# Two-stretch gMLP/conformer trunk on eight cores: the order of affine and gate, of the u blocks, of a table load and of the first loads

## The chip, the cores and the metric

One Trainium2 chip with eight cores, all running the same program on their own share of the frames. The metric is the device time of one execution, in microseconds, taken on the slowest core. An execution is one launch of the whole trunk.

## The reference

Four layers, each `x += mixer(rmsnorm(x)); x += swiglu(rmsnorm(x))`, then a final rmsnorm; the model width is 1024. Layers 0 and 2 use the spatial-gating mixer (SGU), layers 1 and 3 a convolution module, which the change doesn't touch. The SGU, cut to what matters:

```python
def sgu_mixer(h, w_in, b_in, ln_g, ln_b, w_s, b_s, w_out, b_out):
    z = jax.nn.gelu(h @ w_in + b_in)                  # (B, T, 6144)
    u, v = z[..., :3072], z[..., 3072:]
    v = layer_norm(v, ln_g, ln_b)                     # over the 3072 channels
    ws = (w_s * tril)[:, :L, :L]                      # 4 heads, chunks of L = 128 frames
    mixed = einsum('hij,bcjhd->bcihd', ws, vc) + b_s  # mixes the frames of a chunk
    y = (u * mixed) @ w_out + b_out
    return y, v
```

## The kernel before, in words

**Frames.** A core has 2240 frames (columns), done in two stretches one after the other (`st` 0 and 1, 1152 and 1088 columns), each through all four layers. A stretch is cut into three tiles of 384 columns (the last of stretch 1 has 320, 64 of them in pieces of 32). x lies in SBUF as `xA` (channels on partitions), its normalised form as `hA`. So there are four SGUs: stretch 0 layer 0 and 2, stretch 1 layer 0 and 2; in the code `l` is 0 or 1.

**Programs.** Each engine has its program written out by hand (`prog_pe`, `prog_act`, `prog_dve`, `prog_pool`, `prog_sp`); each runs its list in order, and semaphores with counts join them (`e.wait_ge(*c_x.at(key))`). A wait stops everything behind it on its engine. Eight PSUM banks go round: `wait_bank` waits until the reader of the group eight before has freed its bank.

**Norm.** For a tile: ACT squares eight pieces (`act_square`, L625), PE sums them with a matrix of ones (`pe_stats`, L407), ACT takes logarithm and exponential (`act_rstd`, L637 and L641; the gelu needs another table, so a load stands between), and DVE writes eight pieces of `hA` (`dve_h`, L858).

**SGU, v.** `pe_sgu` first makes v: six widths `nb` of 512 channels by nine or ten chunks of up to 128 frames, each a block of eight matmuls (L429). DVE adds the bias into one of three `VT` buffers (L887), ACT takes the gelu into `VN` (L676), DVE takes statistics two blocks later (L953, L958). `v_order` sets the order: in layer 0 widths 0 and 1 go tile by tile, since x arrives tile by tile (tile 0 width 0, tile 0 width 1, tile 1 width 0, ...), then widths 2 to 5 over all chunks. The sums of tile 1's and tile 2's norm stand after the fourth block of the tile before (`i == 3`). After the first block of width 2 stands a row sum (`pe_rowsum`, L452). When all statistics are there, ACT takes logarithm and exponential of the variance (L688, L691), and DVE scales `VN` (L903).

**SGU, mixing and projection.** `SGU_ORDER` writes out PE's order over 24 blocks of 128 channels, four heads of six: u blocks (`pe_u`, L464: 24 matmuls; ACT's gelu L705 into `UG`, which holds eight blocks), mixes (`pe_mix`, L475) and after each head its projection (`pe_wo`, L489: 144 matmuls that read six `UG` blocks). Four u blocks come first, then mixes and u blocks in turn, but for mix 4 and mix 21, which no u block follows. For each mix and tile, DVE scales and shifts it out of PSUM into `FT[4 or 5]` (the affine, L926), then multiplies into `UG` (the gate, L936), one tile after the other; the gate waits for the affine's semaphore. In stretch 1 DVE handles the sample rows of v in between (`dve_sample`). The last head's projection goes tile by tile, the others channel block by channel block.

**Queues.** POOL issues all weights into a ring of three slots (`ring_load`, L1226), each when the slot's last reader is done. In the very first SGU, widths 1 and 2 wait until x's tiles 1 and 2 have landed. SP issues x (`sp_x`, two DMAs a tile), the biases of v (`sp_bias`), the constants, the convolution's shuffles and the outputs. At the start SP issues x tile 0, parameters, bias 0, x tile 1, bias 1, x tile 2 and the constants without a wait. Between the stretches it issues `sp_x(1, 0..2)`, each half behind the final norm of its tile, and then the six outputs of stretch 0. Chunk 6 of stretch 1 may be written only when the outputs of tiles 0 and 2 have left (`wait_y`), u only when tile 1's have.

Of the kernel before, what the change touches and what calls it, by code (L numbers as in the profile page):

```python
# [8 lines left out]
AF = mybir.ActivationFunctionType  # L9
# [4 lines left out]
KC = 8  # L14
# [18 lines left out]
NSLOT = 3  # L33
# [74 lines left out]
def build_program():  # L108
# [32 lines left out]
    with ExitStack() as es:  # L141
# [135 lines left out]

        def tiles_of(st):
# [36 lines left out]

        SGU_ORDER = []
        _u = 4
        SGU_ORDER += [("u", dc) for dc in range(_u)]
        for _hd in range(4):
            for _mc in range(6):  # L320
                SGU_ORDER.append(("mix", 6 * _hd + _mc))
                if _u < min(24, 6 * _hd + NUG) and (6 * _hd + _mc) not in (4, 21):
                    SGU_ORDER.append(("u", _u))
                    _u += 1
# [8 lines left out]
        def v_order(l, chunks):  # L333
# [80 lines left out]
        def pe_sgu(e, st, layer, t_v, tiles):  # L414
# [5 lines left out]
            for nb, i, ci, cc0, rows, tt in v_order(l, chunks):  # L420
# [11 lines left out]
                if l == 0 and nb < 2 and tt < 2 and i == 3:  # L432
                    pe_stats(e, st, site, t_v, tt + 1)
# [220 lines left out]
        def act_sgu(e, st, layer, t_v, tiles):  # L654
# [4 lines left out]
            for g, (nb, i, ci, cc0, rows, tt) in enumerate(v_order(l, chunks)):  # L659
# [18 lines left out]
                if l == 0 and nb < 2 and tt < 2 and i == 3:  # L678
                    act_rstd(e, st, site, t_v, tt + 1)
                if nb == 2 and i == 0:  # L680
# [4 lines left out]
                    free_bank(rs, c_rs.at(rs))  # L685
            for g, g0, g1, rows in v_groups(st, chunks):
# [185 lines left out]
        def dve_sgu(e, st, layer, t_v, tiles):  # L872
# [3 lines left out]
            for g, (nb, i, ci, cc0, rows, tt) in enumerate(groups):  # L876
# [15 lines left out]
                if l == 0 and nb < 2 and tt < 2 and i == 3:  # L892
                    dve_h(e, st, ("m", 0), t_v, tt + 1, range(KC))
# [12 lines left out]
            if st == 1:  # L906
                e.tensor_scalar(out=VS[0:32, :], in0=VS[0:32, :], scalar1=SC[0:32, 2, 9:10],
                                scalar2=SC[0:32, 3, 9:10], op0=ALU.mult, op1=ALU.add).then_inc(
                                    *c_vs.tick((st, l, "norm")))
            for hd in range(4):  # L910
                for mc in range(6):
                    dc = hd * 6 + mc
                    for tt, (c0, n) in enumerate(tiles):
                        key = ("mix", st, l, dc, tt)
                        par = c_mixf.n % 2
                        e.wait_ge(*c_mm.at(key))
                        e.wait_ge(*c_cb.at((st, l, dc)))
                        if c_gated.n >= 2:
                            e.wait_ge(c_gated.sem, c_gated.n - 1)
# [605 lines left out]
```

## Time and profile before

| | |
|---|---|
| median of three runs (all three) | 4320.31 us (4320.31, 4439.87, 3803.19) |
| profiled execution, its own time | 3805.25 us |
| span on the slowest core (core 4; all cores) | 3803.7 us (3797.8 to 3803.7) |
| PE (TensorE) busy | 3655.8 us, 96% |
| DVE, ACT, POOL busy | 1830.3, 1113.7, 371.6 us |
| the chain that ended last | PE 89%, DVE 5%, issue 2%, DMA 2%, ACT 2% |

The span runs from the first to the last instruction; the execution's own time holds 1.6 us more around it. Times of rows count from the span's start. "Idle before" is how long the engine stood still ahead of the row's first instruction, and the name behind the arrow is what ended it. Rows of the timeline merge neighbours of one kind (x24: 24 of them), and their second number is the stretch that they cover.

### The profile page before, as it was taken

Reading aid. Unit: us, or ns where it says so; the run is one execution under the profiler, and the core shown is the slowest. Engines: PE = TensorE matmul, PEld = TensorE weight load, DVE = VectorE, ACT = ScalarE, POOL = GpSimd, SP = SyncE. Lnnn points to the kernel's source line nnn. Section 1 sums busy time; section 2 is a strip of 40 time slices with the busy share of each in tenths; the row PEclk is TensorE's granted clock in tenths of the full one; section 3 lists DMA queues with packets and bytes.
Section 4 is the critical chain, followed back from the end, with each engine's and each line's share of the span. In section 5 each row is a group of like instructions: output and inputs, shape, how many; then the busy total and the mean of one; then the engine's idle time right before and its main releaser. Section 6 shows DMA issues by size and latency. Waiting matters only on the chain.

```text
span 3803.7 us, 66629 instructions; the slowest of 8 cores (3797.8 to 3803.7 us)
## 1 busy us (share of the span) xinstructions
PE 3655.8 (96%) x24003; PEld 2321.4 (61%) x24040; DVE 1830.3 (48%) x3490; ACT 1113.7 (29%) x2068; POOL 371.6 (10%) x393
## 2 busy tenths in 40 slices
PE   5999999899999999999899999989999999999998
PEld 2566666666466666666446666666664666666665
DVE  4876215621777324632487732464238873235422
ACT  3323113611322212621441221253124222125411
POOL 0001110011000111011000011101100101110110
PEclk8999999999999999999999999999999999999999
DMA  6445677656544667566744476886674566679666
GB/s 126 62 65 70 73 67 104 100 74 67 78 67 68 78 69 96 101 82 68 149 55 69 68 78 63 87 111 82 63 78 50 68 73 71 65 81 107 70 66 93
DMA packets 567019, 300.79 MB, mean 79 GB/s; under 512 B 196336, under 2 KB 561136, under 8 KB 566640
## 3 DMA queue, kind: packets, MB, share of 16 engines
q0 software_dynamic: 506576, 240.31, 55.8%
q1 hardware_dynamic: 60128, 56.22, 7.1%
q8 instruction: 205, 3.36, 0.4%
q14 instruction: 110, 0.90, 0.1%
HBM read 500.23 MB, written 9.93 MB: 134 GB/s over the span
## 4 chain that ended last, share of the span: by engine, by line
PE 89%; DVE 5%; issue 2%; DMA 2%; ACT 2%; DVEq 0%; SPq 0%; ACTq 0%; POOLq 0%
PE ps L583 33%; PE ps L596 16%; PE ps L429 9%; PE ps L489 9%; PE ps L464 7%; PE ps L509 6%; PE ps L519 3%; PE ps L549 3%; PE ps L407 1%; PE ps L475 1%; DVE BIG L903 1%; DMA xA<-xT 1%; DVE hA L858 1%; PE ps L563 1%; DVE FT L926 1%
## 5 line engine op out<-in xcount | busy, mean ns | idle before, releaser
L583 PE MATMUL ps<-hA,RING 128*128 128x384 bf16 (+3 forms) x8448 | 1267.5, 313 | 0.0
L583 PEld LDWEIGHTS ps<-hA,RING 128*128 128x128 bf16 x8448 | 826.4, 98 | 438.1
L1174 DVE TENSOR_TENSOR BIG<-ps,FT 128x384 bf16<-128x384 f32 (+2 forms) x528 | 276.3, 525 | 932.0 <-PE ps L583 929.8
L596 PE MATMUL ps<-BIG,RING 128*128 128x384 bf16 (+3 forms) x4224 | 636.5, 313 | 1.3 <-DMA RING<-ffn_w_down 1.3
L596 PEld LDWEIGHTS ps<-BIG,RING 128*128 128x128 bf16 x4224 | 413.2, 98 | 220.5 <-issue 1.6
L807 ACT ACTIVATE FT<-ps 128x384 f32<-128x384 f32 (+2 forms) x528 | 244.4, 465 | 977.0 <-PE ps L583 953.9
L429 PE MATMUL ps<-RING,hA 128*128 128x512 bf16 (+1 forms) x1739 | 399.6, 385 | 42.0 <-DMA RING<-sgu_w_in 27.8
L489 PE MATMUL ps<-AUX,RING 128*128 128x384 bf16 (+3 forms) x2304 | 367.1, 322 | 30.1 <-DVE AUX L936 26.6
L625 ACT ACTIVATE SQ<-xA 128x384 bf16<-128x384 f32 (+3 forms) x432 | 190.9, 490 | 638.8 <-DVE xA L1189 536.4
L464 PE MATMUL ps<-hA,RING 128*128 128x384 bf16 (+3 forms) x2304 | 360.4, 314 | 0.3
L429 PEld LDWEIGHTS ps<-RING,hA 128*128 128x128 bf16 (+1 forms) x1776 | 173.0, 99 | 264.4 <-issue 71.1
L489 PEld LDWEIGHTS ps<-AUX,RING 128*128 128x128 bf16 x2304 | 230.2, 100 | 161.6 <-issue 42.3
L1189 DVE TENSOR_TENSOR xA<-ps,xA 128x384 f32<-128x384 f32 (+3 forms) x192 | 100.8, 525 | 465.6 <-PE ps L596 465.3
L705 ACT ACTIVATE AUX<-ps,PPS 128x384 bf16<-128x384 f32 (+3 forms) x288 | 157.6, 558 | 510.4 <-PE ps L464 509.2
L464 PEld LDWEIGHTS ps<-hA,RING 128*128 128x128 bf16 x2304 | 220.3, 98 | 115.5 <-issue 1.2
L858 DVE SCALAR_TENSOR_TENSOR hA<-xA,PPS,FT 128x384 bf16<-128x384 f32 (+3 forms) x384 | 198.9, 582 | 104.6 <-ACT FT L641 104.6
L509 PE MATMUL ps<-hA,RING 128*128 128x384 bf16 (+3 forms) x1536 | 232.5, 314 | 1.7 <-DVE BIG L1017 1.7
L1226 POOL DMA_DIRECT2D RING<-ffn_w_gate x88 | 77.0, 875 | 1341.3 <-PE ps L583 824.3
L509 PEld LDWEIGHTS ps<-hA,RING 128*128 128x128 bf16 x1536 | 150.1, 98 | 82.8 <-issue 2.4
L887 DVE TENSOR_TENSOR AUX<-ps,AUX 128x512 f32<-128x512 f32 (+1 forms) x222 | 151.8, 685 | 87.8 <-PE ps L429 86.8
L676 ACT ACTIVATE BIG<-AUX 128x512 bf16<-128x512 f32 (+1 forms) x210 | 130.5, 628 | 207.3 <-DVE AUX L887 206.9
L982 DVE SCALAR_TENSOR_TENSOR xA<-ps,xA 128x384 f32<-128x384 f32 (+3 forms) x288 | 148.8, 524 | 84.4 <-PE ps L489 79.5
(86 smaller groups left out, 2500.0 us busy)
## 6 DMA issues: line engine op xcount, KB each, us to landing
RING<-ffn_w_gate POOLq DMA_DIRECT2D x88, 512.0 KB, 8.7
RING<-ffn_w_up POOLq DMA_DIRECT2D x88, 512.0 KB, 10.9
RING<-ffn_w_down POOLq DMA_DIRECT2D x64, 704.0 KB, 10.4
RING<-sgu_w_in POOLq DMA_DIRECT2D x24, 1024.0 KB, 11.1
RING<-sgu_w_in POOLq DMA_DIRECT2D x48, 512.0 KB, 6.1
RING<-sgu_w_out POOLq DMA_DIRECT2D x32, 768.0 KB, 8.1
RING<-conv_w_pw POOLq DMA_DIRECT2D x32, 512.0 KB, 10.7
BIG<-AUX SPq DMA_DIRECT2D x64, 140.0 KB, 4.2
```

The costliest lines, as they stand in the source:

```text
L429: mm = e.matmul(ps[0:rows, b, :], lhsT=hA[:, kc, cc0:cc0 + rows], rhs=wv[:, kc, :], start=(kc == 0), stop=(kc == KC - 1))
L464: mm = e.matmul(ps[:, b, 0:n], lhsT=w[:, kc, off:off + 128], rhs=hA[:, kc, c0:c0 + n], start=(kc == 0), stop=(kc == KC - 1))
L489: mm = e.matmul(ps[:, b, 0:n], lhsT=w[:, kc, off:off + 128], rhs=UG[:, dc % NUG, c0:c0 + n], start=(kc == 0), stop=(kc == 5))
L509: mm = e.matmul(ps[:, b, 0:n], lhsT=w[:, kc, j * 128:(j + 1) * 128], rhs=hA[:, kc, c0:c0 + n], start=(kc == 0), stop=(kc == KC - 1))
L583: mm = e.matmul(ps[:, b, 0:n], lhsT=w[:, kc, j * 128:(j + 1) * 128], rhs=hA[:, kc, c0:c0 + n], start=(kc == 0), stop=(kc == KC - 1))
L596: mm = e.matmul(ps[:, b, 0:n], lhsT=w[:, kc, :], rhs=A_[:, kc, c0:c0 + n], start=(kc == 0), stop=(kc == 21))
L625: e.activation(out=SQ[:, tt % 2, kc, 0:n], in_=xA[:, kc, c0:c0 + n], func=AF.Square).then_inc(*c_sq.tick((st, site, tt, kc)))
L705: e.activation(out=UG[:, dc % NUG, c0:c0 + n], in_=ps[:, bank(key), 0:n], func=AF.Gelu_apprx_tanh, bias=pcol("binu", l * 24 + dc)).then_in ...
L807: e.activation(out=FT[:, 4 + c_gate.n % 2, 0:n], in_=ps[:, bank(key), 0:n], func=AF.Silu).then_inc(*c_gate.tick(key))
L858: e.scalar_tensor_tensor(out=YS[st][tt][:, kc, 0:n] if kind == "z" else hA[:, kc, c0:c0 + n], in0=xA[:, kc, c0:c0 + n], scalar=pcol(GAIN[k ...
L887: e.tensor_tensor(out=VT[0:rows, g % 3, :], in0=ps[0:rows, bank(key), :], in1=BV[0:rows, nb * 512:(nb + 1) * 512], op=ALU.add).then_inc(*c ...
L1174: e.tensor_tensor(out=A_[:, mc, c0:c0 + n], in0=ps[:, bank(key), 0:n], in1=FT[:, 4 + c_glu.n % 2, 0:n], op=ALU.mult).then_inc(*c_glu.tick( ...
```

## The change

1. Mixing: `dve_mix` (the affine) and `dve_gate` (the gate) become functions; DVE issues mix 0, mix 1, gate 0, mix 2, gate 1, gate 2 for the three tiles. A mix waits until the gate two before it has read its `FT` buffer.
2. `SGU_ORDER`: no u block follows mixes 3, 4, 21, 22 (before 4, 21), so that u block 7 stands after mix 5 and u block 23 after mix 23, right ahead of a projection.
3. `act_sgu`: an unused logarithm of one column stands behind the last gelu of v, ahead of the wait for the statistics.
4. `v_order` in layer 0: (tile, width) 00, 10, 01, 11, 20, 21. The sums of norm 1 stand after tile 0's width 0, those of norm 2 after the second block of tile 1's width 1; ACT does squares, logarithm and exponential of the norm ahead of the gelu of the block named in `early`.
5. Loads, in both stretches: x tiles 1 and 2 wait on SP until weights 0 and 1 have landed, and weights 1 and 2 wait on POOL until x tiles 1 and 2 have.
6. The outputs of stretch 0 go in the order of tiles 2, 0, 1.

```diff
@@ SGU_ORDER
-                if _u < min(24, 6 * _hd + NUG) and (6 * _hd + _mc) not in (4, 21):
+                if _u < min(24, 6 * _hd + NUG) and (6 * _hd + _mc) not in (3, 4, 21, 22):
@@ v_order
-            first = 2 if l == 0 else 0
-            for tt in range(3 if first else 0):
-                here = [c for c in chunks if c[3] == tt]
-                out += [(nb, nb * len(here) + i) + c for nb in range(first) for i, c in enumerate(here)]
-            return out + [(nb, i) + c for nb in range(first, 6) for i, c in enumerate(chunks)]
+            for tt, nb in ((0, 0), (1, 0), (0, 1), (1, 1), (2, 0), (2, 1)) if l == 0 else ():
+                out += [(nb, i) + c for i, c in enumerate(c for c in chunks if c[3] == tt)]
+            return out + [(nb, i) + c for nb in range(2 if l == 0 else 0, 6) for i, c in enumerate(chunks)]
+
+        def early(l, nb, tt, i):
+            return (tt, nb, i) if l == 0 and nb < 2 else None
@@ pe_sgu
-                if l == 0 and nb < 2 and tt < 2 and i == 3:
-                    pe_stats(e, st, site, t_v, tt + 1)
+                if early(l, nb, tt, i) == (0, 0, 2):
+                    pe_stats(e, st, site, t_v, 1)
+                if early(l, nb, tt, i) == (1, 1, 1):
+                    pe_stats(e, st, site, t_v, 2)
@@ act_sgu
-                if l == 0 and nb < 2 and (tt, i) in ((0, 0), (1, 0)):
-                    for kc in range(KC):
-                        act_square(e, st, site, t_v, tt + 1, kc)
+                for step, t in (((0, 0, 0), 1), ((1, 1, 0), 2)):
+                    if early(l, nb, tt, i) == step:
+                        for kc in range(KC):
+                            act_square(e, st, site, t_v, t, kc)
+                        act_rstd(e, st, site, t_v, t)
...
-                if l == 0 and nb < 2 and tt < 2 and i == 3:
-                    act_rstd(e, st, site, t_v, tt + 1)
...
+            e.activation(out=SC[:, 1, 0:1], in_=EPS[:, 1:2], func=AF.Ln)
             for g, g0, g1, rows in v_groups(st, chunks):
@@ dve_sgu
-                if l == 0 and nb < 2 and tt < 2 and i == 3:
-                    dve_h(e, st, ("m", 0), t_v, tt + 1, range(KC))
+                for step, t in (((0, 0, 1), 1), ((1, 1, 1), 2)):
+                    if early(l, nb, tt, i) == step:
+                        dve_h(e, st, ("m", 0), t_v, t, range(KC))
...
+            mixf0[st, l] = c_mixf.n
             for hd in range(4):
                 for mc in range(6):
                     dc = hd * 6 + mc
...
+                    dve_mix(e, st, l, dc, tiles, 0)
+                    for tt in range(3):
+                        if tt < 2:
+                            dve_mix(e, st, l, dc, tiles, tt + 1)
+                        dve_gate(e, st, l, dc, tiles, tt)
...
+        def dve_mix(e, st, l, dc, tiles, tt):
+            c0, n = tiles[tt]
+            key = ("mix", st, l, dc, tt)
+            f = 4 + c_mixf.n % 2
+            e.wait_ge(*c_mm.at(key))
+            e.wait_ge(*c_cb.at((st, l, dc)))
+            if c_mixf.n - mixf0[st, l] >= 2:
+                e.wait_ge(c_gated.sem, c_mixf.n - 1)
...
+            mf.then_inc(*c_mixf.tick(key))
+            free_bank(key, c_mixf.at(key))
+
+        def dve_gate(e, st, l, dc, tiles, tt):
+            c0, n = tiles[tt]
+            key = ("mix", st, l, dc, tt)
+            f = 4 + c_gated.n % 2
+            e.wait_ge(*c_mixf.at(key))
+            e.wait_ge(*c_ug.at(("u", st, l, dc, tt)))
+            e.tensor_tensor(out=UG[:, dc % NUG, c0:c0 + n], in0=FT[:, f, 0:n], in1=UG[:, dc % NUG, c0:c0 + n],
+                            op=ALU.mult).then_inc(*c_gated.tick((st, l, dc, tt)))
@@ prog_pool
-                            if (st, l) == (0, 0) and nb in (1, 2):
+                            if l == 0 and nb in (1, 2):
                                 for a in range(2):
-                                    e.wait_ge(*d_x[nb, a].at(0))
+                                    e.wait_ge(*d_x[nb, a].at(st))
@@ sp_x
+            if tt > 0:
+                key = ("wv", st, 0, tt - 1)
+                e.wait_ge(*d_ring[load_no[key] % NSLOT].at(key))
@@ prog_sp
-                for tt, (c0, n) in enumerate(t_final):
+                for tt in (2, 0, 1) if st == 0 else range(3):
+                    c0, n = t_final[tt]
```

## Rows read from the trace of the kernel before

**Rows 1.** Waits of PE, whole run: us in total, times, longest us

```profile
PE ps L429 <- DMA RING<-sgu_w_in: 27.8, 2, 17.2
PE ps L489 <- DVE AUX L936: 26.6, 13, 4.9
PE ps L407 <- ACT SQ L625: 21.1, 13, 7.5
...
PE ps L489 <- DVE FT L926: 3.5, 4, 1.0
PE ps L475 <- DVE BIG L903: 1.7, 4, 0.8
```

**Rows 2.** Timeline of the start: start us, us, what, idle before

```profile
11.82 1.76 ACT L625 ACTIVATE SQ<-xA 128x384 bf16<-128x384 f32 x4 [3.26 <-DMA xA<-xT]
...
15.66 4.32 DVE L858 SCALAR_TENSOR_TENSOR hA<-xA,PPS,FT 128x384 bf16<-128x384 f32 x8 [14.32 <-ACT FT L641]
...
24.81 7.38 PE L429 MATMUL ps<-RING,hA 128*128 128x512 bf16 x24 [10.61 <-DMA RING<-sgu_w_in]
...
27.11 0.88 POOL L1226 DMA_DIRECT2D RING<-sgu_w_in  x1 [24.55 <-DMA xA<-xT]
...
89.66 0.82 PE L452 MATMUL ps<-WSM,ONES 128*128 128x128 bf16 x4
```

**Rows 3.** The chain, undisturbed stretches of PE: start us, us, what

```profile
106.58 10.74 PE ps L429 x49
...
175.06 3.58 PE ps L464 x24
179.11 3.58 PE ps L464 x24
...
235.49 21.48 PE ps L489 x144
```

**Rows 4.** DMA, 0 to 100 us: queues (packets, MB, share), issues (to landing)

```profile
q0 software_dynamic: 5200, 5.24, 37.9%
q1 hardware_dynamic: 4896, 7.34, 28.6%
...
RING<-sgu_w_in POOLq DMA_DIRECT2D x5, 1024.0 KB, 21.9
xA<-xT SPq DMA_DIRECT2D x6, 768.0 KB, 20.4
```

**Rows 5.** DMA issues from 80 to 86 us, one load alone

```profile
RING<-sgu_w_in POOLq DMA_DIRECT2D x1, 1024.0 KB, 9.7
```

**Rows 6.** Busy by stretch; last three: granted clock, DMA share, GB/s

```profile
25.00:50.00 25.00, 7.83 (x26) 2.93 (x26) 2.67 (x4) 5.60 (x10) 1.75 (x2) 0.72 1.01 209
```

**Rows 7.** Timeline where the second stretch begins

```profile
1861.28 10.78 SPq L1389 DMA_DIRECT2D yT<-BIG  x2
...
1863.48 9.75 PE L429 MATMUL ps<-RING,hA 128*128 128x512 bf16 x31 [3.25 <-DVE hA L858]
...
1895.90 17.85 PE L429 MATMUL ps<-RING,hA 128*128 128x512 bf16 x71 [0.85 <-DVE hA L858]
```

**Rows 8.** Timeline of DVE in the mixing, first SGU

```profile
184.26 0.61 DVE L926 SCALAR_TENSOR_TENSOR FT<-ps,PPS,AUX 128x384 f32<-128x384 f32 x1
...
185.05 0.56 DVE L936 TENSOR_TENSOR AUX<-FT,AUX 128x384 bf16<-128x384 f32 x1 [0.17 <-DVE FT L926]
...
185.52 0.61 DVE L926 SCALAR_TENSOR_TENSOR FT<-ps,PPS,AUX 128x384 f32<-128x384 f32 x1
```

**Rows 9.** Timeline, two projections that waited, first SGU

```profile
188.19 1.10 PE L489 MATMUL ps<-AUX,RING 128*128 128x288 bf16 x6 [3.42 <-DVE AUX L936]
...
324.18 10.88 PE L489 MATMUL ps<-AUX,RING 128*128 128x288 bf16 x61 [2.17 <-DVE AUX L936]
```

**Rows 10.** Timeline, table load ahead of the mixing, first and third SGU

```profile
154.83 1.28 ACT L688 ACT_TABLE_LOAD   x1 [2.32 <-DVE MV L958]
...
1984.52 1.28 ACT L688 ACT_TABLE_LOAD   x1 [0.38 <-DVE MV L958]
```

More of the change, by code:

```diff
@@ L275, in bank @@
             return group_no[key] % 8
+        mixf0 = {}
         def tiles_of(st):
@@ L912, in dve_sgu @@
                     dc = hd * 6 + mc
[L913 to L919, printed above, removed]
-                        parts = mix_parts(st, c0, n)
-                        for w in (32, 128):
-                            at = [p[0] for p in parts if p[4] == w]
-                            if at:
-                                i0 = parts[0][3] if w == 32 else 0
-                                a, k = at[0], len(at)
-                                mf = e.scalar_tensor_tensor(
-                                    out=FT[:, 4 + par, a:a + k * w].rearrange("p (a i) -> p a i", i=w),
-                                    in0=ps[:, bank(key), a:a + k * w].rearrange("p (a i) -> p a i", i=w),
-                                    scalar=pcol("lng", l * 24 + dc),
-                                    in1=CB[:, dc:dc + 1, i0:i0 + w].to_broadcast([128, k, w]),
-                                    op0=ALU.mult, op1=ALU.add)
-                        mf.then_inc(*c_mixf.tick(key))
-                        free_bank(key, c_mixf.at(key))
-                        e.wait_ge(*c_mixf.at(key))
-                        e.wait_ge(*c_ug.at(("u", st, l, dc, tt)))
-                        e.tensor_tensor(out=UG[:, dc % NUG, c0:c0 + n], in0=FT[:, 4 + par, 0:n],
-                                        in1=UG[:, dc % NUG, c0:c0 + n],
-                                        op=ALU.mult).then_inc(*c_gated.tick((st, l, dc, tt)))
+                    dve_mix(e, st, l, dc, tiles, 0)
[3 more added lines that the diff above has]
+                        dve_gate(e, st, l, dc, tiles, tt)
                     if mc == 0 and hd in (1, 2):
@@ L947, in dve_sgu @@
             dve_h(e, st, ("f", layer), tiles, 2, range(KC))
+        def dve_mix(e, st, l, dc, tiles, tt):
[6 more added lines that the diff above has]
+                e.wait_ge(c_gated.sem, c_mixf.n - 1)
+            parts = mix_parts(st, c0, n)
+            for w in (32, 128):
+                at = [p[0] for p in parts if p[4] == w]
+                if at:
+                    i0 = parts[0][3] if w == 32 else 0
+                    a, k = at[0], len(at)
+                    mf = e.scalar_tensor_tensor(
+                        out=FT[:, f, a:a + k * w].rearrange("p (a i) -> p a i", i=w),
+                        in0=ps[:, bank(key), a:a + k * w].rearrange("p (a i) -> p a i", i=w),
+                        scalar=pcol("lng", l * 24 + dc),
+                        in1=CB[:, dc:dc + 1, i0:i0 + w].to_broadcast([128, k, w]),
+                        op0=ALU.mult, op1=ALU.add)
+            mf.then_inc(*c_mixf.tick(key))
[8 more added lines that the diff above has]
+                            op=ALU.mult).then_inc(*c_gated.tick((st, l, dc, tt)))
         def dve_v_stats(e, st, l, group):
```

## The prediction

> **What bounds the kernel now.** I read four views, in this order. The page's first part: TensorE (PE) is busy 3655.8 of 3803.7 us on the slowest core, so 148 us is all that a change of order can win, plus what PE loses at the lower of its two clocks. Then PE's waits [rows 1], to see which of the 148 us the diff can touch: 27.8 us for weights of the first v blocks (two waits, the longest 17.2), 26.6 + 3.5 us in projections (L489) that wait for VectorE's (DVE's) gate or affine, 1.7 us for the normalised v. The larger part of the rest, in the convolution and the norms, is not touched. Then the timeline, to see what each wait ends on. Last the DMA view of the first 100 us, since the new waits stand in two DMA queues.
>
> **The start, first stretch.** Before, tile 0 does v blocks 0 and 1, then tile 1, then tile 2. Blocks of width 0 start at 24.8, when the first weights land, and run dry after 24 matmuls in 7.4 us [rows 2]; the next weights come after 17.2 us of idle time [rows 1]. The row sum, right behind the first block of width 2, is at 89.66 [rows 2]; a v block is 8 matmuls of 10.74 / 49 = 0.219 us [rows 3], so width 2 begins at 89.66 - 1.75 = 87.9. I work out where it begins after.
>
> How long loads take: one weight load alone lands in 9.7 us [rows 5]. Five loads of 1.05 MB held the 16 DMA engines for 37.9% of 100 us, so 7.6 us each; 7.34 MB of the other queue took 28.6 us, so an x tile (1.57 MB) takes 6.1 us [rows 4]. The difference 9.7 - 7.6 = 2.1 us is what one load costs beside its transfer.
> - First weights: before, x tile 1 and a bias moved at the same time; tile 1 was complete at 27.1 [rows 2], 2.3 us later, so about 5 us of it and 1 us of bias lay in front of 24.8. Now neither is issued before the weights have landed: 24.8 - 6 = 18.5.
> - x tile 1, issued then: 18.6 + 6.1 + 2.1 = 26.8. Weights 1: + 9.7 = 36.5. x tile 2: + 8.2 = 44.7. Weights 2: + 9.7 = 54.4, and up to 62 with the small constants behind tile 2 in the same queue.
> - PE: tile 0, 24 matmuls in 7.4 us [rows 2], 18.5 to 25.9. Tile 1's norm: from the second half of tile 0 landing (11.8) to its first h (15.66 + 0.6) took 4.4 us [rows 2], so tile 1 starts at 26.8 + 4.4 = 31.2; eight matmuls at h's pace, 4.32 / 8 = 0.54, are 4.3 us, and sixteen at about 0.3 (between 0.219 and twice that, since the granted clock was 0.72 in the stretch with gaps [rows 6]) are 5: 40.5. Weights 1 have landed. Width 1 on tile 0 (5.3) and two blocks on tile 1 (3.5): 49.3. The norm of tile 2 has no cover but the third block (1.75): sums 1.5 (eight matmuls of 21.48 / 144 [rows 3] and the way there), table load 1.28 as in [rows 10], and 2.6 to the first h (the 4.4 without 1.76 of squares): tile 2 starts at 54.7. Then 4.3 + 5 + 5.3 us: width 2 begins at 69.3, and its weights are there.
> Gain 87.9 - 69.3 = 18.6 us. Bounds: with every link as slow as in the full queue it is a loss of 21.5 us (third rival); with no gap at all beyond the first weights, 18.5 + 144 x 0.219 + the sums of two norms + the two paced stretches, some 60, a gain of 28. I take 18.6, the rows of a load alone being nearest to a chain in which one thing moves at a time.
>
> What queues behind the new waits: on SP, behind tile 1, the bias of width 1 (needed at 40.5, issued at 18.7) and behind tile 2 mask, spatial weights, four biases and the conv state (needed from 69, issued from 36.6). On POOL, behind weights 2, only loads that wait for a ring slot anyway. On ACT the squares and the norm now stand ahead of the first gelu; VT's three buffers and eight banks take up tile 0's three blocks meanwhile. All hidden; were the constants late, width 2 would be later by as much.
>
> **The start, second stretch.** The same order and waits come at 1863.5, but there nothing was missing: width 0 starts when h is there, and the third tile starts at 1895.9, after 32.4 us, with 3.25 and 0.85 us of idle time around it [rows 7]. After: tile 0 8.1 us (of the 9.75 for 31 matmuls, eight take 4.3 at h's pace, the others 0.237 each [rows 7]); sums 1.5; norm 2.6 (no table load, since no gelu stands between); tile 1 9.1 (4.3 + 16 x 0.3); width 1 on tile 0 5.3 and two blocks 3.5; sums 1.3; norm with table load 3.9, the third block inside it. Sum 35.3: 2.9 us later than before. Bounds -1 (full clock throughout) to +5 (norm 2 waits for a late tile 2). The outputs of the first stretch (six DMAs) now stand behind tile 2's load, which waits for weights 1: issued near 1874 instead of 1861.3 [rows 7]. Tile 2 and tile 0 go first, since chunk 6 waits for these; it is due near 1900. I cost it at nothing; second rival.
>
> **The mixing.** A gate waits 0.17 us for its affine; the next affine, which waits for nothing, starts 0.09 us before the gate's recorded end; one tile takes 185.52 - 184.26 = 1.26 us, a block of three 3.78 [rows 8]. With the next affine in front, the gate's wait is over when it comes to the head. Only the third affine waits, for the first gate's buffer. A block: 3 x (0.61 + 0.56) + 0.17 - 5 x 0.09 = 3.23, so 0.54 saved; the first gate of a block comes at 1.63 instead of 1.34.
> - First head. Before: mix 3, u 7, mix 4, mix 5, projection. After: mix 3, 4, 5, u 7. DVE was in step with PE, at 4.05 us a block (179.11 - 175.06 [rows 3]); now it has mix 3 to 5 at hand from mix 3 on. From mix 4's old start: before 3.78 + 1.34 = 5.1 to the gate that the projection waits for, after -4.05 + 2 x 3.23 + 1.63 = 4.0: 1.1 us, in both SGUs of the first stretch. In the second stretch DVE is never idle from mix 0 on (sample rows lie between), so five blocks count: 5 x 0.54 - 0.3, less 0.6 for a mix that isn't there yet: 1.8, twice. The waits there were 3.42 [rows 9] and at most 4.9 us [rows 1], so none of it is wasted. Sum 5.8.
> - Last head. Mix 21, 22 and 23 now stand together and u 23 behind them, but DVE begins at the same mix 21: 2 x 0.54 - 0.3 = 0.8, four times: 3.1. Waits there: 2.17 [rows 9] and about 1.
> - u 7 later holds its ring slot longer; the next load is needed only after 21.5 us of projection [rows 3]. If that cover went, it would cost the delay, under 1 us.
> - Table. The logarithm's load (1.28 us) ran after DVE's statistics in the first stretch [rows 10]; now it runs before. It ends two of the four waits for normalised v, 0.8 (the longest [rows 1]) and 0.2: 1.0. In the second stretch the load began 0.38 us after ACT fell idle [rows 10]; the extra instruction takes 0.2, and a second group's statistics come later anyway: nothing.
> Bounds for the mixing: +4.8 (first rival) to -25, when all 30 us of L489 but the lower clock's share went.
> The Trainium skill speaks against this part: "VectorE: DVE Perf Modes", section "The DRAIN you can't avoid", says that the next DVE instruction doesn't start until the pipeline has emptied, and that instructions chained without semaphores took as long as with them. By that the block stays at 3.78 and the sum is the first rival's; the two starts in [rows 8] (0.17 us after the affine's end, 0.09 before the gate's) differ by whether a result is awaited, so the trace doesn't agree, and I go by it.
>
> **Sum.** -18.6 + 2.9 - 5.8 - 3.1 - 1.0 = -25.6 us. The profiled execution took 3805.25 us (span 3803.7 and 1.6 around it). It stands 0.05% above the lowest of the three runs shown (3803.19) and 12% under their median, 4320.31, which lies among times that its profile doesn't explain; my time is for an execution like the profiled one: 3780.
>
> **Rivals.**
> 1. DVE's wait isn't won back: the affine in front only delays the first gate, by 0.8 us in each projection of the last head and of the second stretch's first head, 0.5 in the first stretch's. 4 x 0.8 + 2 x 0.8 + 2 x 0.5 - 1.0 = +4.8 instead of -9.9: 3805.25 - 18.6 + 2.9 + 4.8 = 3794. For: six instructions of DVE in either order. Against: [rows 8]. 0.12.
> 2. The delayed outputs hold chunk 6's gelu in the second stretch. PE stops once three VT buffers and eight banks are full, 11 x 1.75 = 19 us later, so it decides from a landing near 1920. For: 4.1 MB behind a new wait, and outputs issued at 1861 into a full queue. Against: after 1881 only weights 2 compete. Some 8 us: 3788. 0.08.
> 3. Slower: the chain of five landings. If each link takes what the same transfers took in the full queue, 20.4 for an x tile and 21.9 for weights [rows 4], it runs 24.8, 45.2, 67.1, 87.5, 109.4; width 2 begins at 109.4, 21.5 later than before, and the kernel takes 3805.25 + 21.5 + 2.9 - 9.9 = 3820. It decides from 17 us per link on, (87.9 - 18.5) / 4. For: those are the medians of this stretch. Against: they shared the engines; alone it was 9.7 [rows 5]. 0.06.
>
> **How the numbers follow.** The forecast, 3780, gets 0.74. The range: up to rival 1 and a start weaker by 6 us, 3800; down to a start of 26 and a mixing of 16, without a loss in the second stretch, 3763. It leaves out rival 3 and the outer edges. A change of 2%, about what a measurement of this kernel can tell from no change, is 76 us: under 3729 more than PE's touchable waits would have to go, 0.02; over 3881, several chains like rival 3's, 0.02; within, 0.96.
>
> **What would show it.** Right: PE's first block near 18.5, the row sum near 71, its wait for weights a few us; gates without the 0.17 in two of three; L489's waits near 20 us instead of 30, the table load of the first stretch ahead of the statistics. Wrong: a wait for weights 1 or 2 above 5 us; gates that still wait each time; waits for DVE (first gate) grown in the last head; the second stretch's third tile later than 1900 less the gain; or new waits on chunk 6.

## The result, and the profile after

The changed kernel took 3772.57 us (median of five runs; the profiled execution 3765.98, the kernel before's 3805.25). The ratio to the kernel before is 0.9905, 95% interval 0.9876 to 0.9934: 0.95% faster, some 36 us. In some executions of either kernel the cores of one die, sometimes of both, get a lower clock and take longer; ratios and the spans of cores given below leave these out. The forecast was 3780, in the range 3763 to 3800. The time fell into it, but the chance of 0.96 stood on "no change that a measurement can tell", and the interval of this one lies well clear of 1.

The spans of the two profiled executions differ by 3803.7 - 3764.1 = 39.6 us; 25.6 were forecast. First PE's waits over the whole run of the kernel after:

```profile
PE ps L497 <- DVE AUX L972: 18.4, 8, 3.5
...
PE ps L435 <- DMA RING<-sgu_w_in: 5.2, 1, 5.2
...
PE ps L472 <- DVE FT L957: 0.7, 4, 0.2
PE ps L483 <- DVE BIG L914: 0.7, 2, 0.4
```

Against [rows 1]: the waits for weights fell from 27.8 to 5.2, those of the projections (L489 before, L497 now) from 26.6 + 3.5 to 18.4, those for the normalised v from 1.7 to 0.7. New is 0.7 in a u block (L472) that waits for an affine to free its bank. Together some 35 us less; others grew a little, and a part of the 39.6 isn't a wait at all: with the same 24003 matmuls PE's busy time, too, fell from 3655.8 to 3645.4 us. PE's timeline of the start, to be held against [rows 2]:

```profile
21.53 7.50 PE L435 MATMUL ps<-RING,hA 128*128 128x512 bf16 x24 [5.23 <-DMA RING<-sgu_w_in]
...
34.89 16.65 PE L435 MATMUL ps<-RING,hA 128*128 128x512 bf16 x62 [2.23 <-DVE hA L868]
...
53.21 1.89 PE L435 MATMUL ps<-RING,hA 128*128 128x512 bf16 x8
56.99 0.38 PE L435 MATMUL ps<-RING,hA 128*128 128x512 bf16 x1 [1.89 <-DVE hA L868]
...
71.44 0.82 PE L460 MATMUL ps<-WSM,ONES 128*128 128x128 bf16 x4
```

The row sum came at 71.44 instead of 89.66: 18.2 us, 18.6 forecast. DVE in the mixing, against [rows 8]; a row with x3 or x2 holds two affines (one of them in two shapes) or two gates in a row:

```profile
162.72 1.17 DVE L957 SCALAR_TENSOR_TENSOR FT<-ps,PPS,AUX 128x32 f32<-128x32 f32 x3
163.80 0.45 DVE L972 TENSOR_TENSOR AUX<-FT,AUX 128x288 bf16<-128x288 f32 x1
164.35 0.62 DVE L957 SCALAR_TENSOR_TENSOR FT<-ps,PPS,AUX 128x384 f32<-128x384 f32 x1
164.89 1.02 DVE L972 TENSOR_TENSOR AUX<-FT,AUX 128x384 bf16<-128x384 f32 x2
165.82 1.16 DVE L957 SCALAR_TENSOR_TENSOR FT<-ps,PPS,AUX 128x32 f32<-128x32 f32 x3
```

A block takes 165.82 - 162.72 = 3.10 us (forecast 3.23; three tiles at [rows 8] were 3.78), and no gate stands behind a wait for its affine any more (two of three were forecast); the third affine starts 0.10 us behind the first gate's end at 164.25. The projections, against [rows 9]: the first and the last head of the first SGU. The first line is the kernel before's, the row behind the six matmuls of [rows 9]:

```profile
189.45 21.73 PE L489 MATMUL ps<-AUX,RING 128*128 128x384 bf16 x133 [0.16 <-DVE AUX L936]
```

```profile
167.50 21.28 PE L497 MATMUL ps<-AUX,RING 128*128 128x288 bf16 x139 [1.92 <-DVE AUX L972]
...
300.77 8.36 PE L497 MATMUL ps<-AUX,RING 128*128 128x288 bf16 x61 [1.92 <-DVE AUX L972]
```

The stall of 3.42 is 1.92, and what follows is faster too; the 6 + 133 matmuls took 1.10 + 21.73 us, the 139 now 21.28; the 61 of the last head 10.88, now 8.36. That is the part that I had not priced, and the clock shows it. Busy time by stretch, each stretch one projection with the stall before it; the number behind the count is the granted clock, a mean of the two levels, 1.2 GHz being half of 2.4. Before, first and last head of SGU 1, first head of SGU 2 and last head of SGU 4 (of the eight, seven lie between 0.88 and 0.95, and the last head of SGU 3 is at 1.00):

```profile
183.00:212.00 29.00, 25.05 (x170) 0.94 0.29 37
320.00:351.00 31.00, 27.45 (x168) 0.89 0.36 43
1083.00:1112.00 29.00, 25.50 (x172) 0.88 0.30 37
...
3120.00:3152.00 32.00, 27.82 (x167) 0.95 0.35 38
```

and after, first and last head of SGU 1 (five of the eight are at 1.00, the first heads of SGU 2, 3 and 4 at 0.93 and 0.94):

```profile
164.50:189.00 24.50, 22.49 (x155) 1.00 0.35 44
298.00:325.00 27.00, 24.75 (x166) 1.00 0.34 42
```

I cut both spans at the first instruction of each kind of work (row sum, first u, each projection, feed-forward, convolution) and compare piece by piece:

| piece | forecast, us | measured, us |
|---|---|---|
| start, first stretch (to the row sum) | -18.6 | -18.2 |
| start, second stretch | +2.9 | +0.3 |
| heads 0 and 3 of four SGUs (eight projections and the mixes at them, less the waits for v below) | -8.9 | -20.3 |
| of that: PE's stalls in the projections | -8.9 | -11.7 |
| waits for normalised v (table) | -1.0 | -1.0 |
| feed-forward and convolution, not touched | 0 | -1.5 - 1.2 + 1.45 + 1.2 = -0.05 |

The pieces sum to -39.3; the other 0.3 lie in the end of the kernel. The last line shows what luck is worth: the convolution's normalisation with the product behind it, the same code before and after, took between 49.3 and 52.6 us. Differences of one piece under 2 us are read below only where they repeat. Taken as medians of the eight cores instead of the slowest core's, the heads, the waits for v included, gained 21.2 us (slowest core 21.3) and the start 18.3.

### The profile page after: what moved, and what is told of

It reads as the page before. It is cut to its first block, busy times and chain, and to the rows that moved or that the text cites. A ratio compares the mean times of both kernels' runs of the same rounds, so it can differ in the third digit from the quotient of the medians.

```text
span 3764.1 us, 66631 instructions; the slowest of 8 cores (3756.8 to 3764.1 us)
## 1 busy us (share of the span) xinstructions
PE 3645.4 (97%) x24003; PEld 2313.1 (61%) x24040; DVE 1815.5 (48%) x3490; ACT 1109.9 (29%) x2068; POOL 371.5 (10%) x393
## 4 chain that ended last, share of the span: by engine, by line
PE 92%; DVE 4%; issue 2%; DMA 1%; ACT 1%; DVEq 0%; ACTq 0%; SPq 0%; POOLq 0%
PE ps L591 33%; PE ps L604 17%; PE ps L435 10%; PE ps L497 9%; PE ps L472 8%; PE ps L517 6%; PE ps L527 4%; PE ps L557 3%; PE ps L413 1%; PE ps L483 1%; DVE hA L868 1%; DVE BIG L914 1%; DMA RING<-sgu_w_in 1%; DMA BIG<-AUX 0%; DVE BIG L1176 0%
## 5 line engine op out<-in xcount | busy, mean ns | idle before, releaser
L497 PE MATMUL ps<-AUX,RING 128*128 128x384 bf16 (+3 forms) x2304 | 357.1, 317 | 18.7 <-DVE AUX L972 18.4
L472 PE MATMUL ps<-hA,RING 128*128 128x384 bf16 (+3 forms) x2304 | 361.4, 314 | 1.0 <-DVE FT L957 0.7
L497 PEld LDWEIGHTS ps<-AUX,RING 128*128 128x128 bf16 x2304 | 226.3, 98 | 144.9 <-issue 25.1
L472 PEld LDWEIGHTS ps<-hA,RING 128*128 128x128 bf16 x2304 | 219.3, 98 | 118.5 <-issue 5.2
L957 DVE SCALAR_TENSOR_TENSOR FT<-ps,PPS,AUX 128x384 f32<-128x384 f32 (+3 forms) x360 | 168.7, 507 | 46.9 <-PE ps L483 36.3
```

The lines of the kernel that those rows point to most:

```text
L472: mm = e.matmul(ps[:, b, 0:n], lhsT=w[:, kc, off:off + 128], rhs=hA[:, kc, c0:c0 + n], start=(kc == 0), stop=(kc == KC - 1))
L497: mm = e.matmul(ps[:, b, 0:n], lhsT=w[:, kc, off:off + 128], rhs=UG[:, dc % NUG, c0:c0 + n], start=(kc == 0), stop=(kc == 5))
L957: mf = e.scalar_tensor_tensor(out=FT[:, f, a:a + k * w].rearrange("p (a i) -> p a i", i=w), in0=ps[:, bank(key), a:a + k * w].rearrange("p ...
```

## Experiments

Three questions: which part of the change works in the mixing; whether the clock really is the unpriced half; what the order and the loads each give at the start. Then what is left to be had.

**Mixing: the order on DVE undone.**

```diff
-                    dve_mix(e, st, l, dc, tiles, 0)
                     for tt in range(3):
-                        if tt < 2:
-                            dve_mix(e, st, l, dc, tiles, tt + 1)
+                        dve_mix(e, st, l, dc, tiles, tt)
                         dve_gate(e, st, l, dc, tiles, tt)
```

> The changed kernel, but each gate stands right behind its own affine again; all else as changed. Theory A (the order on DVE is what works in the mixing): the block of three tiles goes back from 3.10 to about 3.71 us, the waits in the eight head-0 and head-3 projections grow by 0.61 x 2 - 0.2 = 1.0 us each (in head 0 of the second stretch, where five blocks queue up, 2.8), together some 11.7 us, and PE's lower clock behind the longer stalls adds up to 9: 11 to 20 us slower than the changed kernel's 3766, so 3777 to 3786. Rival B (the place of the u blocks does it, DVE's order is worth nothing): block back at 3.71 or not, waits as after, 3766 +- 3.

Profiled execution 3779.74 us; ratio to the kernel before 0.9937 (0.9918 to 0.9956). Against after, the mixing stages together are 13.4 us longer (14.3 by the medians of the eight cores), and a block takes 167.90 - 164.19 = 3.71 us again:

```profile
164.19 0.64 DVE L955 SCALAR_TENSOR_TENSOR FT<-ps,PPS,AUX 128x32 f32<-128x32 f32 x2
...
167.90 0.64 DVE L955 SCALAR_TENSOR_TENSOR FT<-ps,PPS,AUX 128x32 f32<-128x32 f32 x2
```

Theory A, but the place is another. PE's timeline ahead of the first projection:

```profile
162.43 4.02 PE L472 MATMUL ps<-hA,RING 128*128 128x288 bf16 x24 [0.83 <-DVE FT L955]
...
169.31 1.10 PE L497 MATMUL ps<-AUX,RING 128*128 128x288 bf16 x6 [2.13 <-DVE AUX L970]
```

The stall in the projection grew only from 1.92 to 2.13; 0.83 stand already before the u block, which waits for the bank of an affine. Three mixes in a row fill PSUM, so a slower affine is paid there as well as in the gate. Over the whole run that wait is:

```profile
PE ps L472 <- DVE FT L955: 6.4, 11, 0.8
```

against 0.7 after.

**Mixing: the u blocks' place undone.**

```diff
-                if _u < min(24, 6 * _hd + NUG) and (6 * _hd + _mc) not in (3, 4, 21, 22):
+                if _u < min(24, 6 * _hd + NUG) and (6 * _hd + _mc) not in (4, 21):
```

> The changed kernel, but u 7 and u 23 stand again where they stood (no u block follows mixes 4 and 21 only). Theory A: only the first heads of the first stretch notice: mix 4 comes 3.6 us later, and the gate that the projection waits for is 3.10 + 1.53 = 4.6 us behind mix 4, 0.5 less than before, so the wait is near 3.4 instead of 1.9; 2 x 1.5 us, and as much again if the clock falls behind stalls of that length: 3 to 7 us slower than 3766, 3769 to 3773. Last heads and second stretch unchanged, since DVE is behind there in either order. Rival B (the place of the u blocks does the work): all eight waits as before, 12 to 20 us slower, 3778 to 3786.

3772.32 us; ratio 0.9923 (0.9908 to 0.9937). The mixing stages are 7.5 us longer (6.0 by the medians): 5.0 in the first SGU, 0.7 to 1.1 in each other. In the first SGU's first head

```profile
165.85 0.28 PE L497 MATMUL ps<-AUX,RING 128*128 128x288 bf16 x1 [0.63 <-DVE AUX L972]
168.94 1.36 PE L497 MATMUL ps<-AUX,RING 128*128 128x288 bf16 x4 [2.81 <-DVE AUX L972]
```

the stalls sum to 3.44, as expected, but what should have stayed grew too: the stalls of the second stretch's first heads from 3.54 to 4.28, that of the last head of the first SGU from 1.92 to 2.46. With 13.4 for DVE's order this makes 20.9: the two parts add up to about the 20.3 of the table, neither is the rival's "all of it".

**The clock: stalls of the kernel before filled.** The added products sum the masked spatial weights into the projection's own bank, which the projection overwrites; they change no result.

```diff
             b = wait_bank(e, key)
+            if (m, tt) == (0, 0) and hd in (0, 3):
+                for _ in range(12 if hd else (20, 28)[st]):
+                    e.matmul(ps[:, b, 0:384], lhsT=ONES[:, :], rhs=WSM[:, 0:3, :], start=True, stop=True)
```

> The kernel before, with matmuls whose result nobody reads (a sum of the masked spatial weights into the projection's own bank, overwritten by it) ahead of the projections of head 0 (20 in the first stretch, 28 in the second) and of head 3 (12): 0.15 us each, 3.0, 4.2 and 1.8 us, a little less than PE stands still there. Nothing else changes, DVE's order included. Theory A (behind a long stall PE runs at its lower clock, and that is the second half of what the heads gained): the stalls shrink to under 1 us each, PE reaches its waits no earlier, but the matmuls behind them run at full clock: rest of head 0 from 22.8, 23.3, 24.2, 23.3 us towards 21 to 22, of head 3's 61 from 10.9, 9.3, 10.1, 11.8 towards 8 to 10: 6 to 10 us faster than the kernel before. Rival B (the rest is paced by DVE's queue or by banks, and the clock is only a companion): rests unchanged, 0 to 3 us slower.

3793.62 us; ratio 0.9977 (0.9963 to 0.9990), faster by doing more. PE's timeline of the first head, behind the kernel before's row of the projection's first instruction, and two of the eight stretches with their clock (all eight are 1.00):

```profile
183.47 0.65 PE L489 MATMUL ps<-AUX,RING 128*128 128x288 bf16 x4
```

```profile
182.11 3.41 PE L485 MATMUL ps<-WSM,ONES 128*128 128x384 bf16 x20
...
186.83 1.10 PE L492 MATMUL ps<-AUX,RING 128*128 128x288 bf16 x6 [0.70 <-DVE AUX L939]
```

```profile
182.00:209.00 27.00, 26.02 (x180) 1.00 0.40 43
...
2966.00:2995.00 29.00, 27.76 (x183) 1.00 0.31 42
```

From the projection's first instruction to the gate that it waits for it is 186.83 - 182.11 = 4.72 us, in the kernel before, whose projection began at 183.47, 188.19 [rows 9] - 183.47 = 4.72: DVE is not touched. What follows is shorter by 1.1 to 2.5 us in seven of the eight projections (the eighth, last head of SGU 3, was at 1.00 already and gained nothing), 12.3 in all (10.8 by the medians of the eight cores). Rival B falls: the rest was not paced by DVE but by a clock that had fallen while PE stood still.

**Start: the order alone.** The changed kernel without its new waits of loads:

```diff
-            if tt > 0:
-                key = ("wv", st, 0, tt - 1)
-                e.wait_ge(*d_ring[load_no[key] % NSLOT].at(key))
...
-                            if l == 0 and nb in (1, 2):
+                            if (st, l) == (0, 0) and nb in (1, 2):
```

> The changed kernel without the new waits of loads on loads (x tiles 1 and 2 issued at once, weights 1 and 2 behind x only in the first stretch, as before); the new order of v blocks stays. Theory A (order and chain each give about half of the start's 18 us): first block back at 24.8, tile 1 at 31 to 41, weights 1 at 49.4 as before, then 5.3 + 3.5 + a norm + 14.6: row sum at 78 to 81 instead of 71.4, 7 to 10 us slower than 3766. Rival B (the chain of loads gives all, the order nothing): row sum at 89 to 90, 18 us slower. Rival C (the order gives all): row sum at 71 to 73, no slower. Second stretch, by every theory: within 2 us of after.

3774.41 us; ratio 0.9930 (0.9914 to 0.9946). PE's timeline:

```profile
35.22 7.53 PE L435 MATMUL ps<-RING,hA 128*128 128x512 bf16 x24 [2.23 <-DVE hA L868]
49.61 10.12 PE L435 MATMUL ps<-RING,hA 128*128 128x512 bf16 x40 [6.86 <-DMA RING<-sgu_w_in]
...
79.86 0.82 PE L460 MATMUL ps<-WSM,ONES 128*128 128x128 bf16 x4
```

Weights 1 land at 49.6, as before, but tile 1 has filled a part of the time. Theory A, link by link; only the second stretch, expected within 2 us of after, was 2.5 longer (see there).

**Start: the waits alone,** put into the kernel before.

```diff
@@ sp_x
+            if tt > 0:
+                key = ("wv", st, 0, tt - 1)
+                e.wait_ge(*d_ring[load_no[key] % NSLOT].at(key))
@@ prog_pool
-                            if (st, l) == (0, 0) and nb in (1, 2):
+                            if l == 0 and nb in (1, 2):
...
-                                    e.wait_ge(*d_x[nb, a].at(0))
+                                    e.wait_ge(*d_x[nb, a].at(st))
```

> The kernel before with the waits of loads on loads alone, all else as before (old order of v blocks, old mixing). Theory A: first block at 21.5, tile 0 runs dry at 29, weights 1 land near 40, then tile 0 width 1 (5.3), tile 1 both widths (7 to 9), tile 2 both widths (10): row sum at 65 to 76, so most of the start's 18 us come from the chain alone, and 14 to 24 us faster than the kernel before. Rival B (the chain needs the order, since width 1 comes second in the old order and waits for the third landing): row sum above 80, less than 10 us faster. The second stretch: within 2 us of before.

3792.14 us; ratio 0.9976 (0.9966 to 0.9986). The profiled core's first blocks start at 19.67, weights 1 land at 38.37:

```profile
19.67 7.94 PE L429 MATMUL ps<-RING,hA 128*128 128x512 bf16 x24 [4.53 <-DMA RING<-sgu_w_in]
38.37 3.57 PE L429 MATMUL ps<-RING,hA 128*128 128x512 bf16 x8 [10.76 <-DMA RING<-sgu_w_in]
...
78.75 0.82 PE L452 MATMUL ps<-WSM,ONES 128*128 128x128 bf16 x4
```

Its row sum lies above what A allowed and below B's 80: A had left out the norms that stand between the tiles, 5.0 us with their sums, and had put the 48 matmuls of tile 1 and of tile 2 at 7 to 10 us each; they took 12.7 and 14.0. Landings differ from core to core by some us, so the start is better read from the median of the eight cores: row sum at 89.95 before, 78.4 with the order alone, 76.75 with the waits alone, 71.7 with both. The two give 11.5 and 13.2 alone and 18.3 together.

**Second stretch: the waits only in the first.**

```diff
-            if tt > 0:
+            if st == 0 and tt > 0:
```

(and weights 1 and 2 behind x only there, as before)

> The changed kernel, with the waits of loads on loads in the first stretch only; order of v blocks and of outputs stays. Theory A (in the second stretch nothing hangs on the loads, the 6 to 7 us of PE's waits there come from the norms): span within 1.5 us of after. Rival B (the third tile of the second stretch waits for x tile 2, held behind weights 1): 2 to 4 us faster than after, the wait of 1.7 us ahead of the third tile gone. Rival C (without them the loads collide with the outputs, as at the start): 2 to 5 us slower.

3767.80 us; ratio 0.9909 (0.9891 to 0.9927). On the profiled core the piece from the layer before to the second stretch's row sum is 0.95 us longer than after: theory A. The eight cores together say otherwise. Their median of this piece is 296.2 us here and 295.4 in the run with the order alone, which lacks these waits too; after it is 293.4 (293.3 to 293.7), and here more of the piece is at the lower clock (20.5 us, 13.7 after). So the waits are worth 2 to 3 us there, the size of rival C. Without them the second half of x tile 1 lands 7.4 to 8.9 us behind the stretch's first block, with them 0.8 to 2.9 us ahead of it. In the old order of blocks that was a wait of PE for tile 1's h; the first line is the kernel before's, the second that of the run with the waits alone:

```profile
1880.45 0.38 PE L429 MATMUL ps<-RING,hA 128*128 128x512 bf16 x1 [2.46 <-DVE hA L858]
```

```profile
1864.05 0.38 PE L429 MATMUL ps<-RING,hA 128*128 128x512 bf16 x1 [0.28 <-DVE hA L858]
```

From the first block to the third tile's first it is, by the medians, 33.7 us before, 30.7 with the waits alone, 32.9 after and 34.9 here. The new order costs 2.2 us against the waits alone, and the waits hide it; 2.9 had been forecast. (The filled kernel before, with nothing changed at that place, shows 32.9, so the 33.7 is uncertain by about a microsecond.) No run takes change 6, the order of the outputs, alone.

**What is left: fillers in the changed kernel.** Before the projections, and 44 before the convolution's second product.

```diff
@@ pe_wo
+            if (m, tt) == (0, 0) and hd in (0, 3):
+                for _ in range(11 if hd == 3 or st == 0 else 22):
+                    e.matmul(ps[:, b, 0:384], lhsT=ONES[:, :], rhs=WSM[:, 0:3, :], start=True, stop=True)
@@ pe_conv
-                    banks = [wait_bank(e, ("pw2", st, l, m, 0)) for m in range(KC)]
+                    banks = [wait_bank(e, ("pw2", st, l, 0, 0))]
+                    for _ in range(44):
+                        e.matmul(ps[:, banks[0], 0:384], lhsT=ONES[:, :], rhs=WSM[:, 0:3, :], start=True, stop=True)
+                    banks += [wait_bank(e, ("pw2", st, l, m, 0)) for m in range(1, KC)]
```

> The changed kernel, with matmuls whose result nobody reads where PE still stands still and its clock falls behind: 11 ahead of the projections of head 3 and of head 0 in the first stretch, 22 ahead of head 0 in the second, 44 ahead of the second pointwise product of the convolution, which waits 7 us for its input. Theory A (clock): head 0 of the second and of both SGUs of the second stretch, 23.1 to 23.4 us for 139 matmuls, falls to about 21.5, and the convolution's product runs at full clock at once: 6 to 12 us faster than after, 3754 to 3760. Rival B (paced otherwise): within 2 us of after, or slower where the filling overshoots a wait.

3765.76 us; ratio 0.9898 (0.9869 to 0.9927), no different from after's; the cores' spans have a median of 3756.2 us, after's 3759.9. By pieces: the first heads of SGU 2, 3 and 4 are 1.67, 1.41 and 1.57 us shorter, all of the clock's loss gone:

```profile
1058.50:1082.00 23.50, 23.47 (x162) 1.00 0.35 45
...
2939.00:2966.00 27.00, 26.89 (x177) 1.00 0.33 46
```

In the convolution nothing was won. The first product there, after and then filled:

```profile
671.30 8.68 PE L557 MATMUL ps<-hA,RING 128*128 128x256 bf16 x64 [6.95 <-ACT hA L805]
683.59 9.64 PE L557 MATMUL ps<-hA,RING 128*128 128x384 bf16 x48 [3.61 <-DVE xA L1149]
```

```profile
666.17 7.31 PE L544 MATMUL ps<-WSM,ONES 128*128 128x384 bf16 x44
673.32 7.15 PE L563 MATMUL ps<-hA,RING 128*128 128x256 bf16 x64
685.39 9.78 PE L563 MATMUL ps<-hA,RING 128*128 128x384 bf16 x45 [4.92 <-DVE xA L1155]
```

The 64 matmuls went from 8.68 to 7.15 us, and the next wait, for DVE, from 3.61 to 4.92: from where the stall or the filling begins to the row behind the second wait it is 683.59 - (671.30 - 6.95) = 19.24 us in the one and 685.39 - 666.17 = 19.22 in the other. Here the clock that was won ahead of a wait for another engine was worth nothing.

**What is left: x tile 1 sooner.** It waits for x tile 0 instead of weights 0.

```diff
-                key = ("wv", st, 0, tt - 1)
-                e.wait_ge(*d_ring[load_no[key] % NSLOT].at(key))
+                if (st, tt) == (0, 1):
+                    e.wait_ge(*d_x[0, 1].at(0))
+                else:
+                    key = ("wv", st, 0, tt - 1)
+                    e.wait_ge(*d_ring[load_no[key] % NSLOT].at(key))
```

> The changed kernel, but at the very start x tile 1 waits until x tile 0 has landed instead of weights 0; all other waits stay. Theory A (the first loads share one rate, so weights 0 come some 2 us later, but tile 1's norm runs beside tile 0's blocks): first block near 23 to 24, tile 1's h near 31 instead of 34.9, weights 1 issued at 26 instead of 30.9 and landed by 36, row sum at 67 to 69 instead of 71.4: 2 to 4 us faster than after. Rival B (weights 0 are pushed back as far as in the kernel before, 24.8, and tile 1 too, as when all loads were issued at once): row sum at 72 to 75, 1 to 4 us slower. The rest of the kernel: as after, within the 2 us by which equal stages differ from run to run.

Here and in the four runs below the intervals are as wide as the differences (ratio 0.9884, 0.9822 to 0.9945), so I go by the cores' spans: median 3760 us, after 3760. Row sum: median of the eight cores 70.5. The theory fell at one link: tile 1 landed at 26.1 on core 5, as it said, but its sums stand behind PE's third block (core 5),

```profile
30.42 1.46 PE L413 MATMUL ps<-SQ,ONES 128*128 128x384 bf16 x8
34.11 0.38 PE L435 MATMUL ps<-RING,hA 128*128 128x512 bf16 x1 [2.23 <-DVE hA L868]
```

so h came at 34.1 instead of 31. With the fillers of the run before in `pe_wo`, and none in `pe_conv`:

> The same, with matmuls whose result nobody reads ahead of the projections of heads 0 and 3 (11; 22 ahead of head 0 in the second stretch), and none in the convolution, where the filled wait only moved to the next one, for DVE. Theory A (clock behind the stall): head 0 of the second, third and fourth SGU each 1.4 to 1.7 us shorter, 4.6 together, as in the run with both fillings; heads 3 unchanged, since their clock is full already; with the start 6 to 9 us faster than after, 3757 to 3760. Rival B (nothing but luck in where the clock falls): within 2 us of the run without the filling.

This run has no ratio. On cores 0 to 3, 3755 to 3760 us, the three first heads take 23.0, 26.1 and 26.2 us, 1.67, 1.41 and 1.56 shorter than on after's profiled core. Then with the sums a block sooner:

```diff
-                if early(l, nb, tt, i) == (0, 0, 2):
+                if early(l, nb, tt, i) == (0, 0, 1):
                     pe_stats(e, st, site, t_v, 1)
```

> As the run before (x tile 1 behind x tile 0, projections of heads 0 and 3 filled), and PE does the sums of norm 1 after the second block of tile 0 instead of the third. Theory A (with tile 1 landing at 26, the sums behind PE's third block are what ends last): sums near 28.5, tile 1's first h near 31 to 32 instead of 34.1, row sum 2 to 3 us sooner, median of the cores 67.5 to 69; the whole 3754 to 3758 on undisturbed cores. Rival B (tile 1 is no sooner, or PE stands still for the sums instead): row sum 70 to 72.

```profile
27.15 1.46 PE L413 MATMUL ps<-SQ,ONES 128*128 128x384 bf16 x8
...
30.84 0.38 PE L435 MATMUL ps<-RING,hA 128*128 128x512 bf16 x1 [0.50 <-DVE hA L871]
```

Theory A: h at 30.84 on core 3, row sum at 67.8 (median of eight). Cores 0 to 3 took 3748 to 3755 us. The same lines in `pe_wo` alone, in the changed kernel:

> The changed kernel with nothing but the filled projections of heads 0 and 3 (11 matmuls; 22 ahead of head 0 in the second stretch). Theory A (clock): 4.6 us in the three heads 0 that still fall behind, so 3756 to 3762 on undisturbed cores. Rival B: within 2 us of 3766.

Cores 3751.6 to 3759.4 us, median 3755.4, after's 3759.9: 4.5 us, the expected size, but a part of it is luck. By the medians the heads give 3.5, since in after only the profiled core had lost clock in the second SGU's first head; the start, which this run doesn't touch, was 1.9 us sooner. Last the unused logarithm, taken out of the version before it:

```diff
-            e.activation(out=SC[:, 1, 0:1], in_=EPS[:, 1:2], func=AF.Ln)
```

> As the run before the last (x tile 1 behind x tile 0, sums of norm 1 a block sooner, projections of heads 0 and 3 filled), without the unused logarithm behind the last gelu of v. Theory A (the table load sooner takes 1.28 us off the chain that ends with the normalised v): the wait of 0.8 us ahead of mix 0 is back in the first SGU and 0.2 in the second, 1.0 us longer in all, nothing in the second stretch; on undisturbed cores the whole is 3749 to 3757. Rival B (the normalised v was not what PE waited for, or the extra instruction delays the first u's gelu): no difference in those two stretches, or 0.2 us shorter.

PE's waits for the normalised v are back at

```profile
PE ps L483 <- DVE BIG L916: 1.8, 4, 0.8
```

0.77 us more in the first SGU and 0.24 in the second, nothing in the other two: the forecast's 1.0. But the time lost is more than these waits: from the first u block to the projection it is 33.4 us instead of 32.2 in the first SGU and 31.6 instead of 31.0 in the second, the same on all eight cores, 1.8 us together. That the rest is the lost overlap of the matmuls on either side of a wait is a guess; no run tests it. The spans of the eight cores have a median of 3754.8.

So the version with x tile 1 and its sums sooner and filled projections is the best here, 5 us (eight cores, without the early table) to 6.5 us (cores 0 to 3: median 3751.7, after's 3758.2) under after by the spans; its timing (ratio 0.9896, 0.9837 to 0.9956) can't tell it from the changed kernel's 0.9905.

## Why the prediction was right or wrong

- **The start, -18.6 against -18.2: right in sum, by errors that cancelled.** The first block came at 21.53, not 18.5: the step "24.8 - 6" took the transfers away at a constant rate, but with less queued beside them the first weights still landed only at 21.3 (median of eight cores; before 24.9). Tile 1 came at 34.9 instead of 31.2. Made good by the pace: tile 1's blocks and the rest of width 1 took 16.65 us instead of 18.1, at a granted clock of 0.86 where 0.72 had been assumed, and width 2 began 12.7 us after tile 2's first matmul, not 14.6. Rival 3 would have put the row sum at 111; it came at 71.44.
- **The start, second stretch, +2.9 against +0.3: wrong, and again two errors.** "There nothing was missing" failed: before, PE waited 2.46 us for tile 1's h, and the waits of loads on loads, put at nothing here, take some 2 to 3 us off either order. And the sum of 35.3 us for the new order measured 32.7 (1862.37 - 1829.65): tile 1 and the width-1 blocks behind it took 16.3 us instead of 17.9, the norms 0.8 less. That the order costs 2.2 us against the waits alone, close to 2.9, is luck. Rival 2 didn't occur: no wait of ACT for an output is in the trace.
- **The mixing's mechanism: right.** No gate waits (two of three were forecast), and a block takes 3.10 (3.23 was forecast; the first gate ends at 1.53, not 1.63). Rival 1 is refuted by that and by the first experiment: DVE's order is worth 13.4 us. By the Trainium skill, "VectorE: DVE Perf Modes", section "The DRAIN you can't avoid", read without its remark that an instruction which isn't held starts earlier, the block would have stayed at 3.78; the trace disagrees, 3.10.
- **The mixing's size: wrong, and this is the term that failed.** "Sum 5.8" for the first heads and "3.1" for the last counted only the time that PE stands still, -8.9; the heads gained 20.3. The stalls themselves gave -11.7, since each block was shorter than forecast and the waits for a bank ahead of the last heads (3.5 us at [rows 1]) went altogether. Most of the other 9 us came from the matmuls behind the stalls, at a clock of 0.88 to 0.95 in seven of eight projections before and 1.00 in five of eight after. The text named "what PE loses at the lower of its two clocks" in its first lines and put it at nothing. The filled kernels show its size: 12.3 us lost before, with DVE's part left as it was, and 4.6 after, so 7.7 won on the profiled cores (7.3 by the medians, 10.8 and 3.5).
- **The table, -1.0: right in its waits, too small in its time.** The removal brings back 1.0 us of waits and costs 1.8.
- **"A change of 2%, about what a measurement of this kernel can tell from no change": wrong.** The comparison's interval is 0.58% wide. My own 25.6 us are 0.67% of the time, so even the forecast as it stood would have shown as faster; the 0.96 for "within" followed from the bound, not from the sum.

## What to carry to other kernels

Price a removed stall twice: by its length, and by the clock of the work behind it, read from the granted clock of that stretch before the change, on all cores. But the second part counts only until the next wait on another engine. Read a piece on all cores before calling a difference nothing: the profiled core alone hid what the waits do in the second stretch. And when two orders meet at a start (what is loaded and what is computed), write the sum for each alone: here they gave 11.5 and 13.2, and 18.3 together.

## What the hardware showed that I had not expected

- Matmuls whose result nobody reads made a kernel faster: 12.3 us less in eight projections of the kernel before, 4.6 in three of the changed one. On the two profiled cores, the stretches with stalls of 2.8 to 5.5 us in all showed 0.88 to 0.95 in nine of ten, and 1.00 with PE kept busy; those with 1.75 to 2.05 us showed 1.00 in five of six. The same stall doesn't always cost the clock: of 1.75 us ahead of the second SGU's first head, after's profiled core went on at 0.93, its core 0 at 1.00.
- In the first 25 us the DMA moved 4.70 MB on the profiled core before, 188 GB/s, and 3.29 MB after, 132 GB/s. In the first 20 us it was 168 and 151 GB/s, with the engines shown as busy for 0.84 and 0.87 of them. Taking 1.57 MB out of the way brought the first weights forward by only 3 to 4 us. Why the rate falls is open.
